# Building the bias vectors behind the first products and spreading them by DRAM-to-DRAM copies

**Profiler page.** The page is one execution under the profiler, slowest core; times in us unless marked ns, Lnnn a source line. Parts: engine busy times, 40 slices in busy tenths (PEclk is TensorE's granted clock), DMA queues, the critical chain, the costliest instruction groups (busy, mean ns, idle before and its releaser), DMA issues. The chain is left out here.

```text
span 1609.9 us, 17517 instructions; the slowest of 8 cores (1590.5 to 1609.9 us)
## 1 busy us (share of the span) xinstructions
PE 1261.3 (78%) x6550; PEld 1065.7 (66%) x6550; DVE 814.7 (51%) x1252; ACT 552.6 (34%) x1004; POOL 338.1 (21%) x310
## 2 busy tenths in 40 slices
PE   3857999999997899999610008278999979887997
PEld 2736877877876687777400007266889868677997
DVE  6683546556553555546720004245454357366884
ACT  3534312312312122234510001434333344356774
POOL 2421322322212122131420000520000233130110
PEclk9978999999999899999855558678999978667999
DMA  5300201201114111106122223322121365354883
GB/s 170 97 14 26 79 27 53 73 33 53 66 40 104 40 53 36 69 27 222 40 41 23 21 24 58 43 75 74 40 74 60 114 190 166 143 173 137 286 270 105
DMA packets 45391, 138.42 MB, mean 86 GB/s; under 512 B 10075, under 2 KB 13837, under 8 KB 44211
## 3 DMA queue, kind: packets, MB, share of 16 engines
q1 hardware_dynamic: 31280, 110.12, 20.9%
q0 software_dynamic: 8608, 15.86, 5.6%
q10 hardware_dynamic: 5420, 11.31, 2.5%
HBM read 130.17 MB, written 9.75 MB: 87 GB/s over the span
## 5 line engine op out<-in xcount | busy, mean ns | idle before, releaser
L717 DVE TENSOR_TENSOR w_lo<-w_raw,w_hi 128x1024 fp32r<-128x1024 f32 (+2 forms) x245 | 261.8, 1082 | 122.4 <-ACT w_hi L709 120.0
L709 ACT ACTIVATE w_hi<-w_raw 128x1024 fp32r<-128x1024 f32 (+2 forms) x245 | 211.8, 883 | 117.2 <-PE ps L792 69.4
L790 PE MATMUL ps<-h,w_hi 128*128 128x512 f32 (+3 forms) x480 | 195.4, 407 | 71.7 <-DVE w_lo L717 48.6
L791 PE MATMUL ps<-h,w_hi 128*128 128x512 f32 (+3 forms) x480 | 191.4, 399 | 0.0
L792 PE MATMUL ps<-h,w_lo 128*128 128x512 f32 (+3 forms) x480 | 191.1, 398 | 0.0
L790 PEld LDWEIGHTS ps<-h,w_hi 128*128 128x128 f32 x480 | 95.0, 198 | 97.3 <-DVE w_lo L717 52.7
L717 DVE TENSOR_TENSOR w_lo<-factor_sums,w_hi 128x512 fp32r<-128x512 f32 x80 | 55.3, 691 | 167.0 <-ACT w_hi L709 166.7
L821 PE MATMUL ps<-block,w_hi 128*128 128x512 f32 x320 | 127.1, 397 | 9.6 <-DVE product_sums L943 9.5
L2245 DVE TENSOR_TENSOR acc<-acc,ps 128x512 f32<-128x512 f32 x160 | 105.1, 684 | 46.7 <-PE ps L792 46.7
L823 PE MATMUL ps<-block,w_lo 128*128 128x512 f32 x320 | 126.5, 395 | 0.0
L822 PE MATMUL ps<-block,w_hi 128*128 128x512 f32 x320 | 126.1, 394 | 0.0
(11 more groups left out here) (367 smaller groups left out, 2846.6 us busy)
## 6 DMA issues: line engine op xcount, KB each, us to landing
w_raw<-w_chunks SPq DMA_DIRECT2D x201, 512.0 KB, 4.5
x_again<-x_t ACTq DMA_DIRECT2D x4, 1024.0 KB, 17.6
x_quarter<-x_t ACTq DMA_DIRECT2D x3, 1024.0 KB, 15.8
bias_rows<-bias_row POOLq DMA_DIRECT2D x3, 1024.0 KB, 44.9
w_raw<-w_chunks SPq DMA_DIRECT2D x8, 384.0 KB, 4.6
bias<-bias_rows POOLq DMA_DIRECT2D x8, 256.0 KB, 5.2
cache_rows<-cache_b ACTq DMA_DIRECT2D x4, 384.0 KB, 4.0
bias<-bias_rows POOLq DMA_DIRECT2D x8, 160.0 KB, 4.8
```

The costliest lines, as they stand in the source:

```text
L709: last = act.activation(dst(hi_of), src, ACT.Copy)
L717: last = dve.tensor_tensor(dst(lo_of), src, dst(hi_of).bitcast(F32), ALU.subtract)
L790: pe.matmul(out, hi, r_hi, start=(n == 0), stop=False)
L791: pe.matmul(out, hi, r_lo, start=False, stop=False)
```

**Starting point.**

| what | value |
|---|---|
| time, median of 3 runs | 1612.65 us (1611.9 to 1615.84) |
| the profiled execution's own time | 1611.71 us |
| its span, slowest core | 1609.9 us |
| TensorE busy (matmul) | 1261.3 us, 78% |
| VectorE busy | 814.7 us, 51% |
| ScalarE busy | 552.6 us, 34% |
| GpSimd busy | 338.1 us, 21% |

**Reference program.**

```python
x = x + 0.5 * rmsnorm(silu(h @ w_gate) * (h @ w_up) @ w_down, post_g)   # h = rmsnorm(x, pre_g), d_ff 2816
h = rmsnorm(x, mix_pre_g)
qa, ka, va, fa, qb, kb, vb, ga, gb = split(h @ w_in)
A = forgetting attention(qa, ka, va, logf)                              # 8 heads
# B: dilated windows (128, 1), (512, 4), (2048, 16), 4 heads each:
s = q . k + rel_bias[t5_buckets(distance)]                              # the bias of this study
x = x + rmsnorm((sigmoid(ga) * (A @ w_proj_a) + sigmoid(gb) * (B @ w_proj_b)) @ w_out, post_g)
x = half_ffn(x, ...)
```

**Change tried.** The six bias products and the one for the sample tokens move from behind the first feed-forward to behind pair 0's first two products. Their tables are loaded early, into parts of `h` that are free then; ScalarE instead of VectorE copies the products out, and the vectors go as they are (4 heads by up to 512) to a small DRAM tensor `bias_vec`. From there GpSimd issues the 128-fold copy to `bias_rows`, DRAM to DRAM, one piece at the start of each pair from 2 to 7, and the copies of the cache buffers at the three pairs after. The pre-norm (`norm`) and the sums behind it are placed between the products of pair 0 instead of after them. The page rows of the sample tokens are made early too.

```diff
     last = FFN_ITERS - 1
-    for half in range(2):
-        s += [("gate1", 0, half), ("up1", 0, half), ("pre_sum", 2 * half), ("pre_sum", 2 * half + 1)]
-        s += [("gate_scale", 0, half), ("up_scale", 0, half)] + ([("norm", 0), ("norm", 1)] if half else [])
-        s += [("gate1", 1, half), ("up1", 1, half), ("gate_scale", 1, half), ("up_scale", 1, half)]
-    s += [("norm", 2), ("norm", 3), ("t_sum", 1), ("t_sum", 3), ("t_sum", 2), ("t_split", 1), ("b_split", 1)]
+    s += [("gate1", 0, 0), ("up1", 0, 0), ("pre_sum", 0), ("pre_sum", 1), ("gate_scale", 0, 0), ("up_scale", 0, 0)]
+    s += [("bias", n) for n in range(len(BIAS_PIECES) + 1)]
+    s += [("gate1", 1, 0), ("norm", 0), ("up1", 1, 0), ("norm", 1), ("gate_scale", 1, 0), ("up_scale", 1, 0)]
+    s += [("pre_sum", 2), ("pre_sum", 3), ("gate1", 0, 1), ("norm", 2), ("up1", 0, 1), ("norm", 3)]
+    s += [("gate_scale", 0, 1), ("up_scale", 0, 1), ("t_sum", 1), ("gate1", 1, 1), ("t_sum", 3), ("t_sum", 2), ("t_split", 1)]
+    s += [("up1", 1, 1), ("b_split", 1), ("gate_scale", 1, 1), ("up_scale", 1, 1)]
...
-    s += [("bias", n) for n in range(len(BIAS_PIECES) + 1)]
...
-EMPTIED_BY = dict(bias="dve", pre_sum="act", post_sum="act", post_row="act", mix_sum="act", mix_row="act",
+EMPTIED_BY = dict(bias="act", pre_sum="act", post_sum="act", post_row="act", mix_sum="act", mix_row="act",
...
+        elif step[0] == "bias":
+            bank = 6 + step[1] % 2
...
-        t0 = Place(B0 + 24576, B0 + 40960)
-        sel_p, sel_s, sel_n = t0("sel_prompt_c", [33, 3, LREL], F32), t0("sel_sample_c", [33, 3, P], F32), \
-            t0("sel_new_c", [33, NB], F32)
-        lane_c = t0("lane_c", [P, NB * NPAGE], I32)
+        sel_at = [(0, 0), (1, 0), (2, 0), (3, 0), (4, HALF), (0, 384)]
+        vec_at = [(7, 0), (4, 0), (6, HALF), (5, 0), (6, 0), (7, 384)]
+        sel_c = [h_f[0:33, k, 0, at:at + c1 - c0] for (k, at), (_, c0, c1) in zip(sel_at, BIAS_PIECES)]
+        vec_c = [h_f[0:3 * HPG, k, 0, at:at + c1 - c0] for (k, at), (_, c0, c1) in zip(vec_at, BIAS_PIECES)]
+        sel_s = h_f[0:33, 5, 0, HALF:HALF + 3 * P].rearrange("p (g y) -> p g y", y=P)
+        sel_n = h_f[0:33, 5, 0, HALF + 3 * P:HALF + 3 * P + NB]
+        lane_c = h_f[:, 5, 0, HALF + 3 * P + 4:HALF + 3 * P + 4 + NB * NPAGE].bitcast(I32)
...
-        bias_row = Place(NCUM0, NCUM0 + 8 * 512)("bias_row", [3 * HPG, 2, 512], F32)
...
+        bias_vec = [nc.dram_tensor(f"bias_vec{g}", [HPG, SPAN[g] + P], F32) for g in range(3)]
         bias_rows = [nc.dram_tensor(f"bias_rows{g}", [HPG, P, SPAN[g] + P], F32) for g in range(3)]
...
+            if n == 3:
+                dve.wait_ge(page_set, 2)
+                dve.wait_ge(vec_out, ALL_VEC_OUT)
...
                 elif kind == "gate1" and step[1:] == (1, 0):
-                    pool.dma_start(rb[0:N_BUCKETS, :], A["rel_bias"]).then_inc(sel_in, 16)
                     pool.wait_ge(mm_done, PRODUCTS["up1", 0, 0].n + 1)
...
                 elif kind == "bias" and step[1] < len(BIAS_PIECES):
 
-                    n = step[1]
-                    g, c0, c1 = BIAS_PIECES[n]
-                    pool.wait_ge(emptied["dve"], PRODUCTS[step].empty)
-                    pool.dma_start(bias_rows[g].ap()[:, :, c0:c1], bias_row[g * HPG:(g + 1) * HPG, n % 2, 0:c1 - c0]
-                                   .unsqueeze(1).broadcast_to([HPG, P, c1 - c0])).then_inc(bias_out[n % 2], 16)
-                elif step == ("win", "gate", 7, 0):
-                    pool_win(pool, step)
-                    for n, name in enumerate(("b1", "b2", "b3")):
-                        c, keep = A["cache_" + name], (127, 256, 256)[n]
-                        pool.dma_start(A["buf_" + name], c[:, c.shape[1] - keep:, :]).then_inc(S("buf_out"), 16)
-                elif kind == "pre_square":
-                    pool_pre_squares(pool, step[1])
-                elif kind == "win":
-                    pool_win(pool, step)
-                elif kind == "down1" and step[1:] == (LAST_DOWN - 1, 0, 0):
-                    pool.wait_ge(mm_done, PRODUCTS["win", "up", LAST_DOWN, 6].n + 1)
-                    for dst, name in ((sel_p, "sel_prompt"), (sel_s, "sel_sample")):
-                        pool.dma_start(dst[:, :, :].rearrange("p g y -> p (g y)"), A[name]).then_inc(sel_in, 16)
-                    pool.dma_start(sel_n[:, :], A["sel_new"]).then_inc(sel_in, 16)
-                    pool.dma_start(lane_c[:, :], A["lane"]).then_inc(sel_in, 16)
-                elif kind == "bias":
+                    g, c0, c1 = BIAS_PIECES[step[1]]
+                    pool.wait_ge(emptied["act"], PRODUCTS[step].empty)
+                    pool.dma_start(bias_vec[g].ap()[:, c0:c1], vec_c[step[1]][g * HPG:(g + 1) * HPG, :]).then_inc(vec_out, 16)
+                elif step == ("win", "up", 1, 0):
                     pool.wait_ge(page_set, 2)
                     for b in range(NB):
                         gather(pool, lfp[:, :, b, :], A["cache_a_logf"], b, lfp_in)
+                elif kind == "win" and step[1] == "gate" and step[3] == 0 and step[2] > 1:
+                    n = step[2] - 2
+                    if n < len(BIAS_PIECES):
+                        g, c0, c1 = BIAS_PIECES[n]
+                        pool.wait_ge(vec_out, ALL_VEC_OUT)
+                        pool.dma_start(bias_rows[g].ap()[:, :, c0:c1], bias_vec[g].ap()[:, c0:c1].unsqueeze(1)
+                                       .broadcast_to([HPG, P, c1 - c0])).then_inc(bias_out[n % 2], 16)
+                    else:
+                        n -= len(BIAS_PIECES)
+                        c, keep = A[f"cache_b{n + 1}"], (127, 256, 256)[n]
+                        pool.dma_start(A[f"buf_b{n + 1}"], c[:, c.shape[1] - keep:, :]).then_inc(S("buf_out"), 16)
+                elif kind == "pre_square":
+                    pool_pre_squares(pool, step[1])
+                    if step[1] == 1:
+                        for n, (g, c0, c1) in enumerate(BIAS_PIECES):
+                            pool.dma_start(sel_c[n], A["sel_prompt"].rearrange("p (g y) -> p g y", g=3)[:, g, c0:c1]
+                                           ).then_inc(sel_in, 16)
+                        pool.dma_start(sel_s, A["sel_sample"].rearrange("p (g y) -> p g y", g=3)).then_inc(sel_in, 16)
+                        pool.dma_start(sel_n, A["sel_new"]).then_inc(sel_in, 16)
+                        pool.dma_start(lane_c, A["lane"]).then_inc(sel_in, 16)
+                        pool.dma_start(rb[0:N_BUCKETS, :], A["rel_bias"]).then_inc(sel_in, 16)
+                elif kind == "win":
+                    pool_win(pool, step)
...
-                    for out in bias_out:
-                        pool.wait_ge(out, ALL_BIAS_OUT)
...
+                elif kind == "bias" and step[1] < len(BIAS_PIECES):
+                    src = product(act, step, vec_c[step[1]].shape[-1])[0:3 * HPG, :]
+                    act.activation(vec_c[step[1]], src, ACT.Copy).then_inc(emptied["act"], 1)
+                elif kind == "bias":
+                    src = product(act, step, 32)
+                    act.activation(bs[:, :, :], src[:, 0:12].rearrange("p (g h) -> p g h", h=HPG), ACT.Copy)
+                    act.activation(bn[:, :, :], src[0:NB, 16:28].rearrange("p (g h) -> p g h", h=HPG), ACT.Copy
+                                   ).then_inc(emptied["act"], 1)
...
+                    if half:
+                        act.wait_ge(vec_out, ALL_VEC_OUT)
...
-                elif kind == "bias" and step[1] < len(BIAS_PIECES):
-                    n = step[1]
-                    w = BIAS_PIECES[n][2] - BIAS_PIECES[n][1]
-                    src = product(dve, step, w)[0:3 * HPG, :]
-                    if n >= 2:
-                        dve.wait_ge(bias_out[n % 2], 16 * (n // 2))
-                    dve.tensor_copy(bias_row[:, n % 2, 0:w], src).then_inc(emptied["dve"], 1)
-                elif kind == "bias":
-                    dve.wait_ge(sel_in, sels_done)
-                    src = product(dve, step, 32)
-                    dve.tensor_copy(bs[:, :, :], src[:, 0:12].rearrange("p (g h) -> p g h", h=HPG))
-                    dve.tensor_copy(bn[:, :, :], src[0:NB, 16:28].rearrange("p (g h) -> p g h", h=HPG)
-                                    ).then_inc(emptied["dve"], 1)
-                    dve.tensor_scalar(page_rows[:, :], page_rows[:, :], PAGE, None, ALU.mult).then_inc(page_set, 1)
-                    dve.wait_ge(page_set, 1)
-                    dve.tensor_tensor(page_rows[:, :], page_rows[:, :], lane_c[:, :], ALU.add).then_inc(page_set, 1)
...
                 elif kind == "t_sum":
+                    if step[1] == 1:
+                        dve.wait_ge(sel_in, sels_done)
+                        dve.wait_ge(const_in, consts_done)
+                        dve.tensor_scalar(page_rows[:, :], page_rows[:, :], PAGE, None, ALU.mult).then_inc(page_set, 1)
+                        dve.wait_ge(page_set, 1)
```

(10 more changed lines are left out.)

**Forecast.** It took TensorE's waits behind VectorE and GpSimd after the first feed-forward, and VectorE at the start, as limits: 1612.65 - 151 - 25 - 10 + 5 + 5 = 1436.65, say 1436 us, range 1416 to 1460.

**Effect.** Change in run time: -9.4%.

The changed kernel takes 1464.97 us (median of 4 runs, 1455.67 to 1466.91) against 1612.88 us (median of 4) on the same chip: ratio 0.9063, 95% interval 0.9016 to 0.9111. 148 us are gone; 1436 us with a range up to 1460 had been forecast. The profiled execution took 1466.91 us, with a span of 1465.0 us.

The account below looks back on a forecast made before the run.

Parts of the forecast that it names:

- 151 us plus 25 us go: After the first feed-forward: TensorE's 151 us wait on VectorE's bias copies goes, and 25 us of the second stall.
- the two waits: TensorE's 151.00 us row matmul wait behind VectorE, and its 25.6 us weight split wait behind the late residual; both go.
- 10 us gained at the start, 5 given back: At the start, norms moved forward use VectorE's slack, 10 us gained; added waits for selection tables and transfers cost 5.
- The term for the bias steps: At the start: 5 us lost to added waits for the selection tables and their transfers, which GpSimd issues between square sums.
- The broadcasts share transfer engines with the weight loads: 5 us lost: Six broadcasts, one a pair some 60 us apart, share transfer engines with the weight loads: 5 us lost.
- The other side: Each of six broadcasts holds back weight loads throughout: 271 us back against 176 gained, about 1707 us; slower given 0.02.

**Why the direction was right and the size was not.**

The forecast was 1436 us, 1416 to 1460: 176 us less than before. The medians of all cores in the profiled executions fell by 144.5 us (span 1603.3 to 1458.8), 32 us short of it. They are split below at three places: the start of pair 2 of the first feed-forward's tile pairs (GpSimd's first weight sum of it), the start of pair 10, and the last row matmul ahead of the mixing layer, where the passage ends.

**The main cause.** The kernel went from 1612.88 to 1464.97 us because nothing in the passage to the mixing layer waits for the 128-fold bias copies any more. Before, VectorE held a bias piece in PSUM until the copy two pieces back had landed (35.69 + 45.24 + 24.42 + 44.33 = 149.7 us), and TensorE's next matmul stood 151.00 us behind it; GpSimd, which issued the copies, got to nothing else from 819 to 1016 us. After, that matmul waits 0.17 us, and the stretch from pair 10 to the last row matmul is 171.4 us shorter on the median core (374.5 to 203.1). The kernel before, changed only so that the bias vectors go to DRAM and the 128-fold copies are issued from there during the attention, has this stretch at 204.5 us and a median span of 1438.6 us against 1458.8: the whole gain comes from what is not waited for, not from making the bias early. Making it early freed nothing in the passage either: before, the bias products filled 6 us of a wait for VectorE's sums, and without them TensorE waits 17.46 us there instead of 9.93.

**"151 us plus 25 us go": right.** The forecast had 176 us for the two waits; 171.4 us is what the stretch lost. That both counted is shown by the kernel before with the copies issued right behind the vectors: VectorE's waits are gone there, GpSimd is still held for 64 us (841 to 905), TensorE waits 47.5 us for a weight split that is late behind GpSimd's late residual, and the stretch gains 123 us. The reverse, the old copies issued by an engine with nothing behind them, was not run, so the two waits are not priced apart.

**"10 us gained at the start, 5 given back": wrong, and the largest miss.** The start became 12.6 us longer (pair 2 at 179.7 us instead of 167.1) where 5 us shorter was forecast, 17.6 us of the 32 us by which the median core missed the sum. The norms did bring 7.9 us, near the 10: in the changed kernel with their old order put back pair 2 started at 187.6 instead of 179.7 us. The term for the bias steps was mis-sized: 20.5 us (167.1 to 187.6) instead of 5. It held the waits for the tables and their transfers, and neither the products' own time nor a wait for their banks. TensorE waits 2.87 us for the `rel_bias` table, works 9 us on the small products (2.71 + 4.85 + 1.44), and stands 13.54 us between them, because the third product needs a PSUM bank that ScalarE empties and ScalarE's list has the first tile's Silu and high part in front, for whose inputs it waits 3.42 and 2.75 us on VectorE, the second time behind GpSimd's product. With the bias steps listed ahead of that scaling the stall was 5.79 us and pair 2 started 7.9 us earlier; the other 12.6 of the 20.5 us were not taken apart by a run. For scale: in the 20 us behind the stall TensorE's granted clock was 0.79, and 1.00 with the stall shortened.

**"The broadcasts share transfer engines with the weight loads: 5 us lost": right mechanism, too small.** With a copy under way four 512 KB weight loads took 10.4 us in the median instead of 3.7, GpSimd's weight sums waited for it (16.3 us once), and pairs 2 to 7 took 395.3 us; in the changed kernel with the copies moved to the attention they took 373.6 us, 21.7 us less. So this term was off by 16.7 us, nearly as much as the start. The net over pairs 2 to 9 is smaller, 10.8 us, by something that the forecast did not have: the kernel before lost 19 us in the one pair that issues three cache copies together (81.0 us instead of 62, with one weight load landing after 24.4 us). Spread one a pair, they left that pair at 62.6 us and the next at 68.0, some 6 us over. That the cache copies are the cause is read from their place, no run moved them alone. The Trainium skill, "DMA: Bandwidth & Descriptors", section "Why a DMA increments its semaphore by 16 and not by 1", says that a DMA runs on the largest number of engines, up to 16, that divides the slowest dimension of both its access patterns. By that rule patterns that start with 4 heads get four. The trace agrees: the DMA share in the old stall was 0.22 to 0.25, a quarter. The same page, "Queues, rings and completion order", says that a DMA engine takes turns between its queues packet by packet; the slower weight loads beside a copy (10.4 us against 3.7) agree with it, without showing that it is the reason.

**The other side.** That the copies might hold the loads back for their whole 45 us each, 271 us in all, did not come about: they cost 21.7 us. Read from DRAM, a copy took 5.9 to 21.7 us and not 45, and the loads beside it were slowed to 10.4 us, not held for its whole length.

**What to carry to other kernels.**

In this kernel the long transfers cost most through the engines that stood in order behind them: the one that waited to reuse their source, and the one that issued the next. Put a small copy between (to DRAM here) and issue the long ones where nothing follows on that queue. A small job moved into an early stage should be placed by the list of the engine that empties its PSUM bank, since the first bank to be reused stopped TensorE here (13.54 us). And a transfer that keeps only a quarter of the DMA engines busy still slowed the weight loads (3.7 to 10.4 us), so it belongs where nothing waits for loads.

**What was not expected of the hardware.**

The source made the copy slow. From one SBUF partition a head, 1 MB written took 44.9 us (median); from DRAM, at the same place of the same kernel, 14.2 us. Both kept about a quarter of the DMA engines busy. Windows of an idle stretch, first of the kernel before, then with the DRAM source (the last two columns are the DMA share and GB/s):

```profile
840.00:860.00 20.00, 0.00 (x0) 0.00 (x0) 0.41 (x1) 0.00 (x0) 1.12 (x1) 0.50 0.22 20
```

```profile
885.00:905.00 20.00, 0.00 (x0) 0.00 (x0) 0.00 (x0) 0.00 (x0) 1.08 (x1) 0.50 0.23 82
```

The same share moved 20 GB/s in the one and 82 GB/s in the other. Why the read from a single partition is that slow was not tried; a source with the rows repeated over many partitions would tell.

GpSimd is held by its own transfers. With copies of 45 us from SBUF under way it stood 43.9 to 44.3 us before its next issue, and with copies of 8.1 to 14.2 us (medians by size) from DRAM 7.35 to 14.81 us, although the profile shows nothing that it waited for. Two of its issues in the kernel before:

```profile
969.66 1.08 POOL L1838 DMA_DIRECT2D bias_rows<-bias_row  x1 [43.92 <-issue]
1014.86 1.09 POOL L1838 DMA_DIRECT2D bias_rows<-bias_row  x1 [44.12 <-issue]
```

What holds it inside an issue, no run here shows.
